# Row blocks of the projection units: three rounded products where two blocks were full width

**Profiler page.** The page is one execution under the profiler, slowest core; times in us unless marked ns, Lnnn a source line. Parts: engine busy times, 40 slices in busy tenths (PEclk is TensorE's granted clock), DMA queues, the critical chain, the costliest instruction groups (busy, mean ns, idle before and its releaser), DMA issues. The chain is left out here.

```text
span 1466.2 us, 19007 instructions
## 1 busy us (share of the span) xinstructions
PE 1343.8 (92%) x7529; PEld 811.6 (55%) x7530; DVE 489.6 (33%) x822; ACT 426.6 (29%) x733; POOL 30.6 (2%) x60
## 2 busy tenths in 40 slices
PE   6899888899999999899998867999999999999995
PEld 3666666775666677567766435544544444444442
DVE  3326644264323335533555225112121111122212
ACT  4334432334433324444452021111111111111111
POOL 1000000010000001000000010000000000000000
PEclk9999998999999999999999988799999999999998
DMA  8763324257876445356410390389999999999990
GB/s 316 263 229 108 109 95 144 77 172 253 277 261 224 158 174 196 131 185 207 173 58 0 132 383 32 120 349 397 396 392 390 369 388 395 390 395 394 389 387 31
DMA packets 112395, 349.81 MB, mean 239 GB/s; under 512 B 5294, under 2 KB 32420, under 8 KB 104017
## 3 DMA queue, kind: packets, MB, share of 16 engines
q1 hardware_dynamic: 109928, 343.91, 62.0%
q10 hardware_dynamic: 2408, 5.11, 1.0%
HBM read 347.93 MB, written 1.07 MB: 238 GB/s over the span
## 5 line engine op out<-in xcount | busy, mean ns | idle before, releaser
L772 PE MATMUL bank<-weights,act_t 128*128 128x512 f32 x336 | 157.3, 616 | 18.2 <-DVE act_t L1940 9.3
L772 PEld LDWEIGHTS bank<-weights,act_t 128*128 128x128 f32 x336 | 65.3, 198 | 89.7 <-issue 86.7
L1269 PE MATMUL bank<-weights,mem_t 128*32 128x512 f32 (+1 forms) x992 | 113.2, 594 | 0.0
L1269 PE MATMUL bank<-work,mem_t 128*32 128x512 f32 (+1 forms) x992 | 113.2, 594 | 0.0
L2483 DVE TENSOR_TENSOR result_low<-bank,result 128x512 fp32r<-128x512 f32 x64 | 44.3, 692 | 131.9 <-ACT result L1814 131.9
L2477 DVE SCALAR_TENSOR_TENSOR work<-work,small,bank 128x256 f32<-128x256 f32 x32 | 15.4, 480 | 213.0 <-ACT work L1791 213.0
L1978 DVE TENSOR_TENSOR weights_low<-weights,ffn_split_weights_high 128x1024 fp32r<-128x1024 f32 x58 | 68.1, 1221 | 39.3 <-ACT ffn_split_weights_high L1515 39.3
L1515 ACT ACTIVATE ffn_split_weights_high<-weights 128x1024 fp32r<-128x1024 f32 x58 | 57.9, 1050 | 51.6 <-DMA weights<-in_w_down 30.2
L1814 ACT ACTIVATE result<-bank 128x512 fp32r<-128x512 f32 x64 | 38.2, 597 | 109.3 <-PE bank L1284 109.3
L1269 PEld LDWEIGHTS bank<-weights,mem_t 128*32 128x32 f32 (+1 forms) x992 | 31.9, 111 | 67.1 <-issue 66.8
L1269 PEld LDWEIGHTS bank<-work,mem_t 128*32 128x32 f32 (+1 forms) x992 | 31.8, 111 | 67.2 <-issue 66.9
(11 more groups left out here) (395 smaller groups left out, 2333.9 us busy)
## 6 DMA issues: line engine op xcount, KB each, us to landing
work<-in_w_expert_gu SPq DMA_DIRECT2D x32, 2048.0 KB, 11.8
weights<-in_w_expert_gu SPq DMA_DIRECT2D x32, 2048.0 KB, 11.4
weights<-in_w_in SPq DMA_DIRECT2D x20, 2048.0 KB, 8.1
work<-in_w_expert_down SPq DMA_DIRECT2D x32, 1024.0 KB, 10.4
side_slot<-in_w_expert_down SPq DMA_DIRECT2D x32, 1024.0 KB, 7.3
side_slot<-in_w_ada SPq DMA_DIRECT2D x12, 2048.0 KB, 8.1
weights<-in_w_gate SPq DMA_DIRECT2D x11, 1024.0 KB, 5.4
weights<-in_w_up SPq DMA_DIRECT2D x11, 1024.0 KB, 8.0
```

The costliest lines, as they stand in the source:

```text
L772: mm = pe.e.matmul(k.bank[b][:, :], u.left[:, u.r0 + r, t * P:(t + 1) * P], k.slots[u.slot][:, r, :], start=u.start and r == 0, stop=u.sto ...
L1269: mm = e.matmul(k.bank[b][lo:hi, :], k.gathered[s][:, x, lo:hi], k.gu[s][:, own * k.KD + x, :], start=(x == 0), stop=(x == k.KD - 1))
```

**Old kernel.**

- time, median of 3 runs: 1468.47 us (1467.92 to 1468.61)
- the profiled execution's time / its span: 1467.9 us / 1466.2 us
- TensorE (PE) busy: 1343.8 us, 92%
- VectorE (DVE) busy: 489.6 us, 33%
- ScalarE (ACT) busy: 426.6 us, 29%
- mean granted TensorE clock: 0.967 of full speed

**Reference program.**

```python
proj = rms_norm(x) @ w_in                       # 1024 -> 3072
q, k, v = h @ w_cq, m @ w_ck, m @ w_cv          # 1024 -> 1024 each
x = x + mixed @ w_out ; x = x + o @ w_co        # 1024 -> 1024 each
x = x + (silu(h @ w_gate) * (h @ w_up)) @ w_down  # 1024 -> 2 x 2816 -> 1024
p_lat = h_lat @ w_in_2 ; p_ctx = h_ctx @ w_in_2 # the second block's mixer, 512 columns a unit
...                                             # attention, recurrence, spatial gating
y = moe_ffn(h, ...)                             # 64 experts, 8 for each token
```

**Modification.** Only the first unit on a left operand (eight of the 47) keeps two full-width row blocks, as its head. In all other units those two blocks become one more chunk of three rounded products, so that a unit has four chunks and the ring of three places goes round across units. ScalarE and VectorE split the first two chunks of the next unit before they take up the results of the current one. The left operand's first two blocks are split as well, after the others. What stood between the full-width blocks and the chunks on TensorE now stands behind the first chunk. The left operand of the down products (the hidden rows) is split in three parts, and the first two are split inside the loop over the gate and up units (j = 5 and j = 9). Some buffers move to make room. The diff, cut to its core:

```diff
 UNIT = 512
-WHOLE, STEP = 2, 2
+STEP, RING, HEAD = 2, 3, 2
...
@@ -417,7 +429,9 @@
 
     def make_units(self):
         a, KD, HALF = self.a, self.KD, UNIT // 2
-        self.units, by_slot, by_chunk, loaded, chunks = {}, {}, {}, [0, 0], 0
+        self.units, by_slot, by_place, loaded, chunks = {}, {}, {}, [0, 0], 0
+
+        heads = [("w_in", 0), ("w_ck", 0), ("w_out", 0), ("w_cq", 0), ("w_co", 0), ("ctx", 3), ("gate_up", 0), ("lat", LAT_UNITS[0])]
 
         def add(name, loads, left, kd, split, **more):
             nonlocal chunks
@@ -427,11 +441,12 @@
             by_slot[slot] = u
             loaded[slot] += 16 * len(loads)
             u.landed = loaded[slot]
-            u.whole = kd if split is None else WHOLE
-            for c in range(u.whole, kd, STEP):
+            u.head = kd if split is None else HEAD if name in heads else 0
+            for c in range(u.head, kd, STEP):
                 chunks += 1
-                u.chunks[c] = chunks, by_chunk.get(c)
-                by_chunk[c] = u
+                place = chunks % RING
+                u.chunks[c] = Chunk(chunks, place * STEP, by_place.get(place))
+                by_place[place] = u.chunks[c]
...
+def tensor_unit(k, pe, name, left, middle=None):
+
+
+    u = k.units[name]
+    if u.head:
+        tensor_head(k, pe, name, left)
+        if middle is not None:
+            middle()
+    for c in u.chunks:
+        tensor_chunk(k, pe, name, c, left)
+        if c == 0 and middle is not None:
+            middle()
+
+
+def tensor_open(k, pe, u, t):
+
+    b = 2 * u.slot + t
+    if u.start:
+        x = k.open[b] = k.use((u.name, t), b)
+        pe.wait_ge(k.emptied[b], x.n - 1)
+    k.uses[u.name, t] = k.open[b]
+    return k.bank[b]
+
+
+def tensor_head(k, pe, name, left):
+    u = k.units[name]
+    for t in range(NT):
+        o = tensor_open(k, pe, u, t)
+        pe.wait_ge(k.S[f"weights{u.slot}_landed"], u.landed)
+        pe.wait_ge(*k.turn_done[left])
+        for r in range(u.head):
+            mm = pe.e.matmul(o[:, :], u.left[:, r, t * P:(t + 1) * P], k.slots[u.slot][:, r, :], start=(r == 0), stop=False)
+    mm.then_inc(pe.up(k.S["head_done"]), 1)
+    assert k.S["head_done"].n == k.head_at(left), name
+
+
+def tensor_unit_whole(k, pe, name, left_ready):
+    u = k.units[name]
+    for t in range(NT):
+        o = tensor_open(k, pe, u, t)
+        pe.wait_ge(k.S[f"weights{u.slot}_landed"], u.landed)
+        pe.wait_ge(*left_ready)
+        for r in range(u.kd):
+            mm = pe.e.matmul(o[:, :], u.left[:, r, t * P:(t + 1) * P], k.slots[u.slot][:, r, :], start=(r == 0),
+                             stop=(r == u.kd - 1))
+        mm.then_inc(pe.up(k.filled[2 * u.slot + t]), 1)
+        u.done = pe.last
+
+
+def tensor_chunk(k, pe, name, c, left):
     S, u = k.S, k.units[name]
-    landed = S[f"weights{u.slot}_landed"]
-    for t in range(NT):
-        b = 2 * u.slot + t
-        if u.start:
-            x = k.open[b] = k.use((name, t), b)
-            pe.wait_ge(k.emptied[b], x.n - 1)
-        k.uses[name, t] = k.open[b]
-        pe.wait_ge(landed, u.landed)
-        pe.wait_ge(*whole_ready)
-        for r in range(u.whole):
-            mm = pe.e.matmul(k.bank[b][:, :], u.left[:, u.r0 + r, t * P:(t + 1) * P], k.slots[u.slot][:, r, :],
-                             start=u.start and r == 0, stop=u.stop and r == u.kd - 1)
-        if u.split is None:
-            mm.then_inc(pe.up(k.filled[b]), 1)
-            u.done = pe.last
-
-
-def tensor_unit_chunk(k, pe, name, c, split_ready):
-    S, u = k.S, k.units[name]
-    pe.wait_ge(S["weights_low"], u.chunks[c][0])
-    pe.wait_ge(*split_ready)
+    chunk = u.chunks[c]
+    pe.wait_ge(S["weights_low"], chunk.number)
+    pe.wait_ge(S["left_low"], k.left_at(left))
+    if c == 0 and left in k.head_order:
+        pe.wait_ge(S["head_low"], k.head_at(left))
     final = u.stop and c + STEP >= u.kd
     for t in range(NT):
         b, ts = 2 * u.slot + t, slice(t * P, (t + 1) * P)
+        o = tensor_open(k, pe, u, t) if c == 0 else k.bank[b]
         for r in range(c, c + STEP):
-            wh, wl = u.split.weights_high[:, r - WHOLE, :], k.weights_low[:, u.slot * k.KD + r, :]
-            row = u.r0 + r - u.split.left_skips
-            lh = u.split.left_high[:, row, ts]
-            ll = u.split.left_low[:, u.r0 + r, ts]
-            pe.e.matmul(k.bank[b][:, :], lh, wh, start=False, stop=False)
-            pe.e.matmul(k.bank[b][:, :], lh, wl, start=False, stop=False)
-            mm = pe.e.matmul(k.bank[b][:, :], ll, wh, start=False, stop=final and r == u.kd - 1)
+            wh, wl = u.split.weights_high[:, chunk.at + r - c, :], k.weights_low[:, u.slot * k.KD + r, :]
+            lh, ll = u.split.left_high[:, u.r0 + r, ts], u.split.left_low[:, u.r0 + r, ts]
+            pe.e.matmul(o[:, :], lh, wh, start=u.start and r == 0, stop=False)
+            pe.e.matmul(o[:, :], lh, wl, start=False, stop=False)
+            mm = pe.e.matmul(o[:, :], ll, wh, start=False, stop=final and r == u.kd - 1)
         if final:
             mm.then_inc(pe.up(k.filled[b]), 1)
     if not final:
         mm.then_inc(pe.up(S["chunk_done"]), 1)
-    u.chunks[c] += (pe.last,)
-    u.done = pe.last
+    chunk.done = u.done = pe.last
 
 
 def tensor_mem_piece(k, pe, n):
 
-    name, c = MEM_UNITS[n // 4], STEP * (n % 4)
-    if c == 0:
-        tensor_unit_whole(k, pe, name, k.uses["mem_turn", 3].emptied)
+    if n == 0:
+        tensor_head(k, pe, MEM_UNITS[0], "mem")
     else:
-        tensor_unit_chunk(k, pe, name, c, (k.S["left_low"], k.left_at("mem")))
+        tensor_chunk(k, pe, MEM_UNITS[n // 4], STEP * (n % 4), "mem")
 
...
+    scalar_unit(k, act, ("gate_up", 0), 0, 2)
     scalar_copies(k, act, ("ctx", 3), k.pc_v, 0)
-    scalar_left(k, act, "ffn", k.act_t, k.ffn_split, 0, k.uses["ffn_turn", 3].emptied)
+    scalar_left(k, act, "ffn", k.act_t, k.ffn_split, k.uses["ffn_turn", 3].emptied)
     for j in range(k.D_FF // 256):
-        scalar_unit(k, act, ("gate_up", j))
+        scalar_unit(k, act, ("gate_up", j), 2)
+        if j in (5, 9):
+            scalar_left_hidden(k, act, (5, 9).index(j))
         if j % 2:
             scalar_hidden(k, act, j - 1)
...
-    for n, r0 in enumerate(range(0, k.KF, KD)):
-        kd = min(KD, k.KF - r0)
-        ks = slice(r0 + WHOLE, r0 + kd)
-        act.own()
-        act.e.activation(k.down_split.left_high[:, ks, :], k.hidden_t[:, ks, :], ACT.Copy).then_inc(act.up(S["left_high"]), 1)
+    scalar_unit(k, act, ("down", 0, 0), 2)
+    scalar_left_hidden(k, act, 2)
+    for r0 in range(0, k.KF, KD):
         for half in range(2):
-            scalar_unit(k, act, ("down", r0, half))
+            if r0 or half:
+                scalar_unit(k, act, ("down", r0, half))
...
-def scalar_left(k, act, name, left, split, r0, ready):
+def scalar_left(k, act, name, left, split, ready):
+
     act.wait_ge(*ready)
-    act.e.activation(split.left_high[:, :, :], left[:, WHOLE:k.KD, :], ACT.Copy).then_inc(act.up(k.S["left_high"]), 1)
-    assert k.S["left_high"].n == k.left_at(name), name
-
-
-def scalar_unit(k, act, name):
-
-    for c in k.units[name].chunks:
-        scalar_chunk(k, act, name, c)
-
-
-def scalar_chunk(k, act, name, c):
+    act.e.activation(split.left_high[:, HEAD:, :], left[:, HEAD:, :], ACT.Copy).then_inc(act.up(k.S["left_high"]), 1)
+    act.e.activation(split.left_high[:, 0:HEAD, :], left[:, 0:HEAD, :], ACT.Copy).then_inc(act.up(k.S["head_high"]), 1)
+    assert k.S["left_high"].n == k.left_at(name) and k.S["head_high"].n == k.head_at(name), name
+
+
+def scalar_left_hidden(k, act, n):
+    r0 = n * k.KD
+    ks = slice(r0, min(r0 + k.KD, k.KF))
+    act.wait_ge(*k.uses["hidden_turn", ks.stop // 2 - 1].emptied)
+    act.e.activation(k.down_split.left_high[:, ks, :], k.hidden_t[:, ks, :], ACT.Copy).then_inc(act.up(k.S["left_high"]), 1)
+    assert k.S["left_high"].n == k.left_at(f"down{n}")
+
+
+def scalar_unit(k, act, name, lo=0, hi=None):
+
     u, S = k.units[name], k.S
-    act.wait_ge(S[f"weights{u.slot}_landed"], u.landed)
-    before = u.chunks[c][1]
-    if before is not None:
-        act.wait_ge(*before.chunks[c][2])
-    act.e.activation(u.split.weights_high[:, c - WHOLE:c - WHOLE + STEP, :], k.slots[u.slot][:, c:c + STEP, :],
-                     ACT.Copy).then_inc(act.up(S["weights_high"]), 1)
+    for c in list(u.chunks)[lo:hi]:
+        chunk = u.chunks[c]
+        act.wait_ge(S[f"weights{u.slot}_landed"], u.landed)
+        if chunk.before is not None:
+            act.wait_ge(*chunk.before.done)
+        act.e.activation(u.split.weights_high[:, chunk.at:chunk.at + STEP, :], k.slots[u.slot][:, c:c + STEP, :],
+                         ACT.Copy).then_inc(act.up(S["weights_high"]), 1)
+        assert S["weights_high"].n == chunk.number, name
 
...
@@ -1558,7 +1611,7 @@
     act.wait_ge(*k.uses["ada_sum", 3].filled)
     scalar_mem_piece(k, act, 1)
     for i, m in enumerate(MAP_ORDER):
-        if i + 2 < 16:
+        if i + 2 < 15:
```

(216 more changed lines are left out.)

59 lines of the change are left out of this document (32 added, 27 removed).

**Forecast.** The prediction took TensorE as the limit where the change acts. From 1468.5 us it subtracted 27.7 us for the exchanged products and added 4 us given back: 1445 us, range 1438 to 1456 us.

**Outcome.** The kernel now needs 0.79% more time.

The changed kernel takes 1480.28 us (median; 1477.87 to 1482.06), the kernel before 1468.22 us in the same comparison. The ratio is 1.0079, 95% interval [1.0064, 1.0094]: slower by 12 us, where 1445 us was forecast.

The account below looks back on a forecast made before the run.

Parts of the forecast that it names:

- the exchange of the products: In units losing their head, four full-width products (3.43 us) become rounded ones (2.72 us): 39 x 0.71 = 27.7 us saved.
- With two chunks made ahead of a unit ... three places in the ring cover that: At the units' weight splits, three ring places were to suffice: a chunk has 5.4 us for 2.3 us of work.
- I give back about 4 us: Loss of about 4 us: three extra attention splits, 3 x 1.22 us, and next-unit splits ahead of additions to the residual.
- The rival named in the forecast: At each unit the first chunk comes late, TensorE waits 2.27 us: 61 us more, 1529 us; chance of slower 0.05.

**Why the prediction was wrong.**

**The main cause of the measured outcome: the order in the queues of the two small engines.** The change is 12 us slower because at three places a split of weights stands on VectorE or ScalarE in front of what TensorE needs next, or behind something that waits for a load. With only the orders at these three places exchanged, and all products and splits as in the change, the kernel takes 1454.86 us: 25.4 us of the change's 1480.28 us were this order, and without it the change is 13.5 us faster than the kernel before. Taken one at a time, the reciprocal put first at the end of the attention gives 10.0 us, the copies of the probabilities put first in the cross attention 6.6 us, and the order of the first stage 10.8 us.

**Right: the exchange of the products.** Four full-width products (3.43 us) against twelve rounded ones (2.72 us) were to save 0.71 us in each of 39 units, 27.7 us. A gate and up unit of 48 rounded products takes 11.01 us in the trace after, and the same unit took 11.72 us before. The gate and up units as a stage are 8.4 us shorter (10 of 11 lose their head: 7.1 us), the lat units 6.5 us (also 10 of 11).

**Wrong: "With two chunks made ahead of a unit ... three places in the ring cover that".** The ring holds the rounded chunks of weights. This step compared one chunk's work on the small engines (2.27 us) with TensorE's time for two chunks (5.4 us), as if the small engines had nothing else in their queues. They take their instructions in order, and a split that waits for a place in the ring or for a load stops what is behind it. At the end of the attention the split waits for a place that TensorE frees at 183.9 us, and the reciprocal behind it, which frees the bank that TensorE needs next, is what TensorE waits for: TensorE stands still for 2.66 us while the split is made. The Trainium skill says in "TensorE: Matmul & The Clock Gate", section "Architectural detail", that the queues of ScalarE and VectorE are strict FIFO; the trace agrees, the reciprocal starts at 186.14, as the split that started at 185.00 ends, though the four small products that it reads had started at 180.47; in the run with the reciprocal in front it started at 181.68, the products that it reads at 181.13.

**Wrong: "I give back about 4 us".** Most of the 4 us was for the extra splits in the attention, 3 x 1.22 us, as work on a busy engine. With the orders exchanged the same splits stand there and the attention takes 84.4 us, before 87.2: it shows no cost of their work. What they cost by their order at the end of the attention was 9.3 us: 2.66 us are the wait itself, and 6.6 us are the clock. The 72 instructions behind the wait took 14.5 us at a granted clock of 0.53 (mostly the lower level, 1.2 of 2.4 GHz), and 7.95 us at 1.00 before; with the wait taken away they took 8 us at 1.00, and where the wait stayed, with only the first stage reordered, they were slow again. The forecast priced every wait at its own length. The Trainium skill, same page, section "HAM oscillation", says that waits for DMA transfers let TensorE's clock fall, so that the work behind them starts at the lower clock; the runs here show it at this place, behind a wait for VectorE that is shorter than those of the page's example.

**The rival named in the forecast came in part.** It was that the first chunk of each unit comes late because the head no longer covers it, at every unit, 1529 us. It came at few units: in the first stage, 5.63 us (before 2.25) because the splits stand behind a norm that waits for its load, and in the down and ctx units, five waits of 7.8 us together, where before TensorE waited 0.8 us for the operand's transposed rows. Through the gate and up and the lat units the splits come in time but for a few tenths.

**Open.** The reordered kernel still has 14 us less gain than the 27.7 us. In its trace TensorE waits 7.7 us for splits in the down and ctx units. ScalarE starts some of them late because it waits for the weights' loads (3.2 us of the waits), and the others, of the ctx units, because they stand behind a norm that waits for the residual rows (4.5 us): the same fault at places where no run exchanged the order. Another 5.2 us is a wait behind one late load in the first stage. No run took these away, so what they are worth is not shown. The stage behind the lat units, whose work is unchanged, is 1.8 us longer with the change and 2.3 us longer with the change reordered; the runs don't tell why.

**What to carry to other kernels.**

Work that is moved ahead in an in-order queue has to be checked for what stands behind it, not only for whether the engine has time: look up, for every place it is put, what it may wait for and which of the instructions behind it the bottleneck waits for. An engine that is busy a third of the time can hold up the critical path by one instruction. A step that TensorE covered (here a full-width head, which needs no split) is also slack for everything behind it, and taking it away makes each such order matter.

**What the hardware showed that was not expected.**

At the end of the attention a wait of 2.66 us was followed by 72 small instructions at a granted clock of 0.53, which cost 6.6 us more, two and a half times the wait. In the kernel before, and with that wait taken away, the same 72 instructions ran at 1.00. The clock had been low shortly before in the runs with and without the wait: 0.53 and 0.50 in the five microseconds of small instructions ahead of the twelve products that come before the 72, and 1.00 for those twelve products. With the 72 instructions right behind those products it stayed there. In the first stage a wait of 5.63 us was followed by twelve products in 4.9 us that take 2.72 us elsewhere, and one of 4.80 us by 5.3 us of instructions that took 2.7 us without it. Not every wait did this: in the kernel before, TensorE waited 2.25 us in the first stage and the clock behind it was 1.00.
